# A hybrid decoder layer on eight cores: the own rows' norm inside the context heads, modulation in four column groups, half-piece loads

**Profiler page.** One profiled execution on the slowest core, in us unless ns is written; L12 is line 12 of the kernel. 1 busy time (PEld: TensorE's weight loads), 2 busy tenths in 40 slices (PEclk: granted clock), 3 DMA queues, 4 the chain that ended last, 5 costly groups with the idle time before them and its releaser, 6 DMA issues.

```text
span 3088.1 us, 42492 instructions; the slowest of 8 cores (3048.3 to 3088.1 us)
## 1 busy us (share of the span) xinstructions
PE 2400.9 (78%) x15064; PEld 1388.8 (45%) x15064; DVE 1122.0 (36%) x1978; ACT 1030.4 (33%) x1807; POOL 516.4 (17%) x631
## 2 busy tenths in 40 slices
PE   3598855887878777769989980976788999997875
PEld 1234422333333333334334440754556776765553
DVE  3534434255656656532111463211222222221211
ACT  2321123356666666631101221322223333332321
POOL 1001000011011111000000002312324334232311
PEclk8699977999999899879999995988989999998897
DMA  9899977989878988398997457999898999999996
GB/s 199 157 170 172 171 145 156 111 117 120 119 112 115 127 108 114 65 130 125 148 149 117 134 158 195 210 197 213 178 211 196 222 195 212 226 174 173 152 174 118
DMA packets 85340, 485.05 MB, mean 157 GB/s; under 512 B 38992, under 2 KB 39888, under 8 KB 58128
## 3 DMA queue, kind: packets, MB, share of 16 engines
q0 software_dynamic: 73760, 428.64, 81.9%
q1 hardware_dynamic: 11376, 53.69, 5.8%
HBM read 890.15 MB, written 168.08 MB: 343 GB/s over the span
## 4 chain that ended last, share of the span: by engine, by line
PE 39%; DMA 35%; ACT 9%; issue 7%; DVE 6%; POOL 2%; DVEq 0%; ACTq 0%; POOLq 0%; SPq 0%
DMA D_out<-big 22%; PE ps L494 16%; PE ps L2240 5%; PE ps L1261 4%; PE ps L1858 4%; DMA big<-D_w_pab 3%; DMA big<-D_w_up_e 3%; DMA big<-D_w_ada 3%; PE ps L286 2%; ACT big L2271 2%; DMA big<-D_x_own 2%; DMA big<-D_xs,big 2%; DMA big<-D_w_head 1%; PE ps L1545 1%; PE ps L1546 1%
## 5 line engine op out<-in xcount | busy, mean ns | idle before, releaser
L2240 PE MATMUL ps<-big 128*128 128x256 bf16 x4992 | 599.0, 284 | 126.1 <-DVE big L2306 57.9
L494 PE MATMUL ps<-big 128*128 128x512 bf16 (+3 forms) x2880 | 629.8, 377 | 37.5 <-DMA big<-D_w_pab 19.8
L2240 PEld LDWEIGHTS ps<-big 128*128 128x128 bf16 x4992 | 504.0, 102 | 224.5 <-issue 145.0
L494 PEld LDWEIGHTS ps<-big 128*128 128x128 bf16 (+2 forms) x2880 | 271.4, 99 | 373.5 <-issue 78.8
L2271 ACT ACTIVATE big<-ps,big 128x256 bf16<-128x256 bf16 x624 | 288.8, 600 | 446.6 <-PE ps L2220 446.6
L2306 DVE SCALAR_TENSOR_TENSOR big<-ps,big 128x512 f32<-128x512 f32 x312 | 222.6, 747 | 322.3 <-DMA D_out<-big 255.9
L2254 PE MATMUL ps<-big 128*128 128x512 bf16 x1248 | 284.9, 383 | 11.2 <-ACT big L2271 7.8
L1261 PE MATMUL ps<-big 128*128 128x512 bf16 x1024 | 267.7, 398 | 6.1 <-DVE big L1087 4.9
L2299 DVE TENSOR_TENSOR big<-ps,big 128x512 bf16<-128x512 f32 x78 | 54.0, 692 | 590.4 <-PE ps L2240 484.1
L2177 POOL DMA_INDIRECT D_out<-big x78 | 124.7, 1598 | 628.7 <-DVE big L2306 416.9
L2254 PEld LDWEIGHTS ps<-big 128*128 128x128 bf16 x1248 | 119.8, 99 | 159.8 <-issue 31.3
(11 more groups left out here) (326 smaller groups left out, 2604.1 us busy)
## 6 DMA issues: line engine op xcount, KB each, us to landing
big<-D_w_ada POOLq DMA_DIRECT2D x24, 2048.0 KB, 37.1
big<-D_w_down_e POOLq DMA_DIRECT2D x21, 2048.0 KB
big<-D_w_gate_e POOLq DMA_DIRECT2D x20, 2048.0 KB
big<-D_w_up_e POOLq DMA_DIRECT2D x20, 2048.0 KB
D_bf_up<-D_w_up_e POOLq DMA_DIRECT2D x12, 2048.0 KB, 50.7
D_bf_gate<-D_w_gate_e POOLq DMA_DIRECT2D x12, 2048.0 KB, 68.4
big<-D_bf_up POOLq DMA_DIRECT2D x12, 2048.0 KB
big<-D_bf_gate POOLq DMA_DIRECT2D x12, 2048.0 KB
```

The source lines that it names most:

```text
L494: i = pe.matmul(bank(b)[0:m, 0:n], w[:, kc, m0:m0 + m], rhs[:, kc, t0:t0 + n], start=(kc == 0), stop=(kc == nk - 1))
L2240: i = pe.matmul(bank(b)[:, h * CAP:(h + 1) * CAP], w[:, kc, fc * 128:(fc + 1) * 128], xgT[s % 2][:, kc, :], start=(kc == 0), stop=(kc == K ...
```

**Starting point.**

| | us |
|---|---|
| median of three runs | 3190.54 |
| fastest and slowest run | 3093.84, 3262.29 |
| span of the profiled execution, slowest core | 3088.1 |
| spans of its eight cores | 3048.3 to 3088.1 |
| PE, DVE, ACT busy | 2400.9, 1122.0, 1030.4 |
| GpSimd's DMA queue, share of 16 engines | 81.9% |

**Task.**

```python
cond = jax.nn.silu(c)
mod = cond @ w_ada[l] + b_ada[l]                    # 2048 -> 6 * 2048
sh_a, sc_a, gt_a, sh_m, sc_m, gt_m = [m[:, None, :] for m in jnp.split(mod, 6, axis=-1)]
h = rmsnorm(x, norm_mix_g[l]) * (1.0 + sc_a) + sh_a
x = x + gt_a * hybrid_mixer(h, ...)                 # h @ w_in -> MLA attention (8 heads) and mLSTM (8 heads), merged by gates
h = rmsnorm(x, norm_ffn_g[l]) * (1.0 + sc_m) + sh_m
x = x + gt_m * hier_moe(h, ...)                     # 32 experts, 2 per token
```

**Change tried.** Context rows get a buffer `hc` of their own, in the room of the attention's and mLSTM's outputs, so `hT` is free for the own rows. Each context head now also norms and transposes one block of 128 own rows. A modulation piece goes to PE as 16 matmuls with 32 output rows each, of which one is real, spread over four column groups; the four partial rows are summed by the matmul that turns a row into columns. Pieces 8 to 19 are loaded in halves into three buffers of half a piece, pieces 20 to 23 in the own rows' stage. The bias comes in as columns, and gates' and latent keys' weights are loaded once for context and own rows. Of the expert matrices 32 instead of 35 are converted early.

```diff
-        cond = A.get(KC, BF16)
+        cond = Room(big, 4416, 3136).get(KC * 32, BF16, shape=[KC, 32])
...
+        hc = Room(big, r1_top, base_top).get(KC * T, BF16, shape=[KC, T])
...
+        wada_h = [A.get(8 * 512, BF16, shape=[8, 512]) for _ in range(3)]
...
+        wada_e = [whole(hmT), whole(oaT)]
+        FIRST, HALVES = 8, 20
+
+        def half_at(n, h):
+            return (2 * (n - FIRST) + h) % 3
...
+        def half_pool(g, n, h):
+            m = 2 * (n - FIRST) + h
+            if m < 2:
+                g.wait_ge(*W("pe_adl", "mm", 5))
+            elif m >= 3:
+                n3, h3 = divmod(m - 3, 2)
+                g.wait_ge(*W("pe_adl", "mm" if h3 else "half", FIRST + n3))
+            g.dma_start(out=wada_h[m % 3].rearrange("p (a k) n -> p a (k n)", a=2),
+                        in_=w_ada[n][:, h * 4096:(h + 1) * 4096].rearrange("p (a n) -> p a n", a=2)).then_inc(*J("wadh%d" % (m % 3), n, h))
+
+        def end_pool(g, n):
+            if n < HALVES + 2:
+                g.wait_ge(*W("pe_mc", "w", 7))
+            else:
+                g.wait_ge(*W("pe_adl", "mm", n - 2))
+            g.dma_start(out=wada_e[n % 2].rearrange("p (a k) n -> p a (k n)", a=4), in_=w_ada[n].rearrange("p (a n) -> p a n", a=4)).then_inc(*J("wade%d" % (n % 2), n))
...
-                i = pe.matmul(bank(b, parts=1), cond[:, kc:kc + 1], wada_l[n % 3][:, kc, :], start=(kc == 0), stop=(kc == KC - 1))
...
+                q = 32 * (kc % 4)
+                i = pe.matmul(bank(b)[q:q + 32, :], cond[:, kc, :], w, start=(kc < 4), stop=(kc >= KC - 4))
+                if kc == 7:
...
+                i = pe.matmul(bank(b)[:, j:j + 1], row4[n % 2][:, j * 128:(j + 1) * 128], four)
...
+            v.tensor_copy(row4[n % 2], bank(pe_bank["adl", n])).then_inc(*I("v_adl", "row", n))
...
-        EARLY = [i for i in range(3 * N_EXP) if i % 2][:35]
+        EARLY = [i for i in range(3 * N_EXP) if i % 2][:32]
+        OWN_CASTS = 2
...
+        def square_act(a, tag, x, xs, tb):
+            nb = len(x)
+            a.wait_ge(*W("nx%d" % (tb % nb), tag, tb))
+            if tb >= 2:
+                a.wait_ge(*W("pe_" + tag, "tr", tb - 2, 1))
+            a.activation(xs[tb % 2], x[tb % nb], AF.Square, accum_out=nssq[tb % 2]).then_inc(*I("a_" + tag, "sq", tb))
+            a.wait_ge(*W("a_" + tag, "sq", tb))
+            a.activation(nrstd[tb % 2], nssq[tb % 2], AF.Sqrt, bias=C_EPS, scale=1.0 / D).then_inc(*I("a_" + tag, "sd", tb))
+
+        def scale_act(a, tag, x, xs, tb):
+            a.wait_ge(*W("v_" + tag, "rstd", tb))
+            a.activation(xs[tb % 2], x[tb % len(x)], AF.Copy, scale=nrstd[tb % 2]).then_inc(*I("a_" + tag, "xs", tb))
+
+        def norm_tr_pe(pe, tag, xs, tb):
+            pe.wait_ge(*W("a_" + tag, "xs", tb))
+            for half in range(2):
+                b = take(pe)
+                for j in range(8):
+                    kc = half * 8 + j
+                    i = pe.transpose(bank(b, BF16)[:, j * 128:(j + 1) * 128], xs[tb % 2][:, kc * 128:(kc + 1) * 128], ident_b)
+                i.then_inc(*I("pe_" + tag, "tr", tb, half))
+                emptied[b] = ("v_" + tag, "hT", tb, half)
+                pe_bank[tag, tb, half] = b
...
+        def own_rows_dve(v, tb):
+
+            for half in range(2):
+                v.wait_ge(*W("pe_no", "tr", tb, half))
+                pb = bank(pe_bank["no", tb, half], BF16)
+                for j in range(8):
+                    kc = half * 8 + j
+                    i = v.tensor_scalar(hT[:, kc, tb * 128:(tb + 1) * 128], pb[:, j * 128:(j + 1) * 128],
+                                        gsc_a[:, kc:kc + 1], sh_a[:, kc:kc + 1], ALU.mult, ALU.add)
+                    i.then_inc(*I("v_no", *(("hT", tb, half) if j == 7 else ())))
...
+            scale_act(a, "no", nxo, nxso, hh)
...
+                square_act(a, "no", nxo, nxso, hh + 1)
...
-        START = "x0 p0 x1 p1 x2 p2 x3 p3 x4 p4 x5 x6 x7 p5 p6 p7".split()
-        ROPE = (0, 2, 2, 2, 2, 2, 2, 2, 0, 3, 3, 3, 3, 2, 0, 0)
-        IN_HEAD = [[11, 12], [13, 14], [15, 16], [17], [18], [19], [20], [], [21, 22]]
-        OWN_PIECES = {1: 21, 3: 22, 5: 23}
+        START = "x0 x1 x2 p0 x3 x4 p1 x5 x6 p2 x7 p3 p4 p5 p6 p7".split()
+        ROPE = (1, 1, 1, 1, 1, 1, 2, 1, 1, 2, 2, 7, 7, 0, 0, 0)
+        IN_HEAD = [[10], [11], [12], [13], [14], [15, 16], [17], [18, 19]]
...
         def ctx_pool(g):
-            for n in range(8):
+            gate_pool(g)
+            for n in range(3, 8):
                 first_pool(g, n)
             after(g, ("v_rope", "end"), ("a_rope", "end"), ("a_nc", "xs", 7), ("pe_nc", "tr", 7, 1))
-            gate_pool(g, "gc", tab_c)
-            kv_pool(g, "kc", kv_c)
-            later_pool(g, 8)
+            kv_pool(g)
+            half_pool(g, 8, 0)
+            half_pool(g, 8, 1)
             ctx_head_w_pool(g, 0)
-            later_pool(g, 9)
-            later_pool(g, 10)
-            for n in IN_HEAD[0]:
-                later_pool(g, n)
-            after(g, ("v_gc", "gates"))
+            half_pool(g, 9, 0)
+            half_pool(g, 9, 1)
             for hh in range(H):
-                if hh == 0:
-                    after(g, ("v_kc", "pss", 1), ("pe_kc", "pss", 1))
-                ctx_head_halo_pool(g, hh)
+                for n in IN_HEAD[hh]:
+                    half_pool(g, n, 0)
+                    half_pool(g, n, 1)
                 if hh + 1 < H:
                     ctx_head_w_pool(g, hh + 1)
-                for n in IN_HEAD[hh + 1]:
-                    later_pool(g, n)
 
...
+                norm_tr_pe(pe, "no", nxso, hh)
...
         def own_sp(sp):
-            after(sp, ("pe_mc", "u", 7, 7), ("v_mc", "st", 7, 7), ("a_mc", "sb", 7))
-            norm_sp(sp, "no", x_own)
+            after(sp, ("v_rope", "end"), ("a_rope", "end"), ("v_gc", "gates"))
+            for tb in range(8):
+                if tb >= 2:
+                    sp.wait_ge(*W("a_no", "xs", tb - 2))
+                sp.dma_start(out=nxo[tb % 2], in_=x_own[tb * 128:(tb + 1) * 128, :]).then_inc(*J("nx%d" % (tb % 2), "no", tb))
+            gate_row_sp(sp, 0, 11)
+            gate_row_sp(sp, 1, 23)
             for n, k in enumerate(("U", "a", "emt")):
                 sp.wait_ge(*(W("v_go", "emt") if k == "U" else W("a_go", k)))
                 sp.dma_start(out=tab_d[n], in_=tab_o["Bn" if k == "emt" else k]).then_inc(*J("tab", k))
 
         def own_pool(g):
-            after(g, ("v_mc", "st", 7, 7), ("a_mc", "sb", 7), ("pe_mc", "u", 7, 7))
-            later_pool(g, 23)
-            gate_pool(g, "go", tab_o)
-            kv_pool(g, "ko", kv_o)
+            end_pool(g, 20)
+            end_pool(g, 21)
+            after(g, ("v_mc", "st", 7, 7), ("a_mc", "sb", 7), ("pe_mc", "u", 7, 7), ("a_no", "xs", 7), ("pe_no", "tr", 7, 1))
             g.dma_start(out=flat(wcq), in_=w_cq).then_inc(*J("wcq", "all"))
-            later_end_pool(g)
-            after(g, ("pe_adl", "mm", 23), *GATES)
+            after(g, ("pe_adl", "mm", 19))
+            for i in range(3):
+                head_w_pool(g, 0, i)
+            end_pool(g, 22)
             head_pack_pool(g, 0)
-            for i in range(4):
-                head_w_pool(g, 0, i)
-            experts_bf16_pool(g, 0, 5)
+            head_w_pool(g, 0, 3)
+            end_pool(g, 23)
+            experts_bf16_pool(g, 0, OWN_CASTS)
 
         def own_pe(pe):
-            norm_pe(pe, "no", OWN_PIECES)
             after(pe, ("v_no", "hT", 7, 1))
-            gate_mm_pe(pe, "go", tab_o)
-            kv_pe(pe, "ko", kv_o)
+            gate_mm_pe(pe, "go", hT)
+            later_pe(pe, 20)
+            kv_pe(pe, "ko", kv_o, hT)
+            later_pe(pe, 21)
             gate_tr_pe(pe, "go", tab_o, True)
+            later_pe(pe, 22)
             pe.wait_ge(*W("wcq", "all"))
             for tg in range(2):
                 for c in range(4):
...
+                if tg == 0:
+                    later_pe(pe, 23)
+                    later_col_pe(pe, 23)
```

More of the change, by code:

```diff
@@ L147, in build @@
         invf, sgn = cv10[:, 0:1], cv10[:, 1:2]
-        C_EPS, C_LNK, C_ONE, C_ZERO, C_LNS = (cv10[:, i:i + 1] for i in (2, 3, 4, 5, 7))
+        C_EPS, C_LNK, C_ONE, C_ZERO, C_LNS, four = (cv10[:, i:i + 1] for i in (2, 3, 4, 5, 7, 8))
         tri_b = A.get(128, BF16)
@@ L261, in later_gate_pool @@
[L261 to L272, removed]
+            g.dma_start(out=wada_f[n % 3].rearrange("p (a k) n -> p a (k n)", a=4), in_=w_ada[n].rearrange("p (a n) -> p a n", a=4)).then_inc(*J("wadf%d" % (n % 3), n))
@@ L283, in later_mm_pe @@
             b = take(pe)
-            pe.wait_ge(*W("wadl%d" % (n % 3), n))
             for kc in range(KC):
-                i = pe.matmul(bank(b, parts=1), cond[:, kc:kc + 1], wada_l[n % 3][:, kc, :], start=(kc == 0), stop=(kc == KC - 1))
+                h, k = divmod(kc, 8)
+                if n < FIRST:
+                    w = wada_f[n % 3][:, kc, :]
+                    if kc == 0:
+                        pe.wait_ge(*W("wadf%d" % (n % 3), n))
```

(76 more changed lines are left out.)

166 lines of the change are left out of this document (73 added, 93 removed).

**Estimate beforehand.** One queue of casting transfers was taken to pace the kernel, with PE nearly as full. Terms -93 - 10 + 12 + 20 + 5 + 10 = -56 us took 3094 to 3038 us; predicted 3035 us, between 2980 and 3115.

**Outcome.** Change in run time: +0.71%.

| | before | after |
|---|---|---|
| median of 20 runs, us | 3109.14 | 3122.2 |
| lowest, us | 3079.61 | 3106.4 |
| ratio, 95% interval | | 1.0071 [1.0043, 1.0098] |
| span of the profiled execution, us | 3088.1 | 3118.5 |

Some executions of either kernel are disturbed and longer; the ratios leave them out, so the time to compare with is about 3,100 us and not the 3190.54 of the first three runs. The change costs 0.7%, some 22 us, where 56 us of gain were forecast; the median of 3122.2 us lies above the forecast range.

A forecast was written before the change was run, and what follows sets the result against it.

The forecast's parts named there:

- The own rows' part: Between context heads and own heads: the 93 us stage goes; remaining own rows' transfers of 13 MB cost 5 us more.
- The start: Start of the kernel: squares ahead of time and an earlier queue should save 10 us.
- Squares ahead of time: In the start: together with an earlier queue, forecast to save 10 us.
- The context heads: Context heads: 12 us more for transfers, 20 us more for the ring of halves, PE even or better.
- the ring of halves: Context heads with two pieces: second half waits for PE, weights behind it too; 20 us more.
- comes out even or better: PE in the context heads: transposes cost about 15 us, column groups give back 26 us over ten pieces.
- Transfers in the heads: Context heads: 8.4 MB of own rows in, three pieces (6.3 MB) out; 2 MB more, 12 us at 163 GB/s.
- the casting queue paces everything: Where the change acts: one queue of casting transfers paces the kernel, DMA at 0.97 to 1.01 of capacity, 157 to 427 us.
- The experts: Experts' stage: three matrices fewer converted early, so loaded in f32; 10 us more.
- The strongest way to slower: Context heads: halves hold up weights, +116 us against -93, experts' 18 on top; about 3135 us; slower had chance 0.10.

**Why the prediction was wrong.**

It forecast 3035 us, faster by over 2% as the likeliest, though its own sum (3038 from 3094 us) is 1.8% and so within 2%; the change made the kernel 0.7% slower, outside the range. **The main cause: the change did take 74 us of norm and transposes off the path, and paid them back in waits that it made itself by where it put things.** Three of them carry it, each measured at the start of the own heads by taking it out: the own block's scaling and a table load ahead of the Silu on ScalarE (31.1 us), the element-wise gate-row stores (27.0 us), and the order of the start together with the late sine (13.4 us). With the scaling and the table load moved ahead, the stores moved into the own heads, and the first loads put behind the memsets, the kernel took 0.9868 of the time before instead of 1.0071; with the old order of the start and the early sine as well, 0.9845 [0.9816, 0.9874]. That is 0.0226, about 70 of the 78 us between forecast and outcome.

Up to the own heads the sum said 66 us less (-93 - 10 + 12 + 20 + 5), and the median core came 18.9 us later. Of these 85 us the start makes 30.5 and the own rows' part 49. These two steps failed.

- **The own rows' part.** The terms are -93 for the stage that goes and +5 for what the own rows then need. From the last state update to the own heads the median core went from 178.6 to 139.5 us, 39 less instead of 88. The norm did leave: PE no longer idles 28.59 us for the first own block, and to the first matmul of the own rows' gates the profiled cores took 15.9 us instead of 90.1, 74 less. From there to the own heads they took 123.8 instead of 89.7 us, 34 more where 5 were forecast. This term is the one that failed most. It priced bytes alone, and neither PE's work on the pieces, in a stretch where PE was busy 77.7 of 89.7 us already and then 90.3 of 123.8, nor what stands in a queue ahead of what. The second gate-row store waited for the last modulation piece with the tables behind it, then took the queue for 28.12 us, and PE idled 20.91 us; with both stores moved the 139.5 us became 124.4. The other waits between the last state update and the own heads are the late second half of piece 19 (8.79 us) and piece 22 (5.37 us).
- **The start.** Forecast 10 us shorter, it became 20.5 us longer (gates' first matmul at 176.6 instead of 156.1 us). This step failed in its sign. "Squares ahead of time" brought nothing: with them kept, and the order and the sine put back, the gates' matmul came at 156.4 us. The new order takes the first modulation piece only after three blocks of rows (74.25 instead of 34.07 us), so its buffer comes free late and the fourth load is issued only at 76.65 us; and the sine after the last block pushes the cosine on DVE in between the last pieces. Restoring one alone brought 4 or 3 us, both together 14.8; putting the first loads behind the memsets brought 5.8.
- **The context heads.** Here the number was right by luck. The forecast gave +12 for bytes, +20 for the ring of halves and nothing for PE, whose share "comes out even or better"; the heads grew by 34.8 us (194.8 to 229.6). As a sum of work the step on PE held (busy 168.5 us before, 160.3 after); as a path it failed. The scaling (2.00 us) and a table load (1.28 us), since the own block's square root evicts the Silu's table, stood between the last projection and the Silu that PE waits for: idle 5.09 us per head instead of 1.78. Moving both under the projections brought 28.8 of the 34.8 us, and moving the gate-row stores by itself 11.1.
- **Transfers in the heads.** The byte count was right: all queues moved 31.45 MB in the heads before and 32.91 with the three edits, 1.5 MB more where 2 were forecast. The mechanism of the ring is there: in the context head with two pieces PE waits 9 us for a half and 8 us for weights even with all three edits, and issuing weights first turned the waits for weights into waits for halves, 11.5 us after 16.9. In size both terms were too much for the edited kernel, or PE's savings cover them: with the three edits the heads took 189.3 us, 5.5 less than before. That the casting queue paces everything, with which the forecast opened, is refuted for the changed kernel: the DMA share in the heads was 0.84, and waits worth 27 and 31 us could be taken away. It is not refuted for the edited one: with the three edits the share is 0.95, so the queue's limit lay close beneath.
- **The element-wise stores** stood in the diff and in no term of the sum. Two stores of 2,048 elements of 4 bytes cost 27.0 us at the own heads, 11.1 of them in the context heads and 15.1 behind them, and some 16 us in the whole.
- **The experts.** Forecast +10 us for three matrices fewer converted; from the own heads to the end the slowest cores of the profiled executions took 2478 and 2491 us, 13 more. That agrees in size, but it was not tested by itself, and this part moved by up to 22 us between the edited kernels.

The strongest way to slower was the head weights held up by halves, at 3135 us. The outcome is near that time and not for that reason.

That the last edited kernel comes near the forecast is in part luck, too. Its own heads start 58.1 us earlier than before, where the sum had 66; but the start gave 0 instead of 10, the own rows' part 55 instead of 88, and the heads took 4 less instead of 32 more.

What stays open: the last 8 us or so between 0.9845 and the forecast's sum, which lies inside the interval; how the 27 us of the stores divide between their length and their place in the queue; and what a ring of four halves would give in the head with two pieces. None of the three was run.

**What to carry to other kernels.**

Work moved into a stage with idle time has to be placed against what that stage's chain waits for: behind the last projection an ACT instruction of 2.00 us and its table load of 1.28 us cost PE 3.31 us in each head, ahead of it nothing. Look in a diff for stores that went from rows to columns: here the cost went with the 2,048 elements and not with the 8 KB, and it fell on whatever was behind them in the queue. Look also at what such a store waits for, since all that is behind it waits with it. When undoing one suspect brings almost nothing, read which wait took its place before clearing it; two suspects can stand one behind the other, and only both together show their price. And compare a forecast term by term: a total, or one stage, can be right by errors that cancel.

**What the runs showed of the hardware that was not expected.**

- Sixteen matmuls of one real row took 3.61 us one behind the other and 1.05 us when spread over four column groups with 32 output rows each, 3.4 times faster. The Trainium skill, "TensorE: Matmul & The Clock Gate", section "Measured speedup vs the span model", has 2.38 times for three column tiles; the trace fits beside it.
- A store of 8 KB in 4-byte elements took 20.7 us to land in one place and 37.5 in another, and the next issue on the same engine's queue took 28.12 us instead of 0.3. While the first was on its way, the core's DMA moved 17 GB/s, and 121 right after it.
- PE's granted clock was lower where it waited more: 0.94 in the context heads before, 0.79 after. Behind 5.09 us of idle eight transposes took 1.01 us, at the lower level (1.2 GHz), and behind 1.78 us of idle 0.61, at or near the upper (2.4 GHz). A small wait thus cost more than itself: with the scaling and the table load moved, 28.8 us came back for 23.2 of idle.
- Three casting loads of 2 MB issued first delayed an 8 KB load on another queue to 42.3 us; issued behind it, 3.0 us in the kernel before.
